# The last sums of a mixture-of-experts step: sample tile as half rows, part of the sums on TensorE, reads in another order

**Profile.** The page is one execution under the profiler, slowest core; times in us unless marked ns, Lnnn a source line. Parts: engine busy times, 40 slices in busy tenths (PEclk is TensorE's granted clock), DMA queues, the critical chain, the costliest instruction groups (busy, mean ns, idle before and its releaser), DMA issues.

```text
span 1223.5 us, 18540 instructions
## 1 busy us (share of the span) xinstructions
PE 1106.1 (90%) x6014; PEld 811.6 (66%) x6014; DVE 903.4 (74%) x1333; ACT 642.7 (53%) x770; POOL 181.9 (15%) x185
## 2 busy tenths in 40 slices
PE   5999999999989999799999999999999999999700
PEld 3899999865444454467777777777777777777500
DVE  4422443365956777579899999989989888888878
ACT  4332221332421233257787777777777777777501
POOL 1000000000110110112222222222222222221102
PEclk9999999998879999899999999999999999999855
DMA  9542221436974143689999999999999999998996
GB/s 341 188 133 80 80 80 40 157 98 202 315 276 132 44 138 120 235 325 381 380 388 391 391 384 385 387 387 381 373 381 383 373 381 379 375 375 314 352 360 210
DMA packets 86545, 339.34 MB, mean 277 GB/s; under 512 B 12561, under 2 KB 36129, under 8 KB 59122
## 3 DMA queue, kind: packets, MB, share of 16 engines
q1 hardware_dynamic: 70130, 301.16, 67.2%
q0 software_dynamic: 16384, 37.78, 8.8%
HBM read 317.00 MB, written 42.86 MB: 294 GB/s over the span
## 4 chain that ended last, share of the span: by engine, by line
PE 46%; DMA 32%; DVE 14%; ACT 6%; issue 2%; SPq 1%; DVEq 0%; POOL 0%; POOLq 0%; ACTq 0%
DMA arena<-in_w_exp_down 28%; PE ps L1828 11%; DVE down_lo L1648 4%; PE ps L2259 4%; PE ps L2067 4%; ACT down_hi L1120 4%; PE ps L2238 3%; PE ps L2239 3%; PE ps L2240 3%; PE ps L1821 2%; PE ps L2242 1%; PE ps L2105 1%; PE ps L2226 1%; DMA arena<-expert_rows 1%; PE ps L2140 1%
## 5 line engine op out<-in xcount | busy, mean ns | idle before, releaser
L1653 DVE TENSOR_TENSOR gu_lo<-w_gu,gu_hi 128x2048 fp32r<-128x2048 f32 (+1 forms) x128 | 258.7, 2022 | 6.4 <-ACT gu_hi L1114 1.1
L1114 ACT ACTIVATE gu_hi<-w_gu 128x2048 fp32r<-128x2048 f32 (+1 forms) x128 | 217.9, 1703 | 0.0
L1648 DVE TENSOR_TENSOR down_lo<-arena,down_hi 128x2048 fp32r<-128x2048 f32 x64 | 146.7, 2293 | 58.0 <-ACT down_hi L1120 58.0
L2238 PE MATMUL ps<-gu_hi,xT_hi 128*112 128x512 f32 x448 | 182.8, 408 | 3.3 <-DVE xT_lo L1658 2.2
L2239 PE MATMUL ps<-gu_lo,xT_hi 128*112 128x512 f32 x448 | 177.9, 397 | 0.0
L2240 PE MATMUL ps<-gu_hi,xT_lo 128*112 128x512 f32 x448 | 177.3, 396 | 0.0
L1120 ACT ACTIVATE down_hi<-arena 128x2048 fp32r<-128x2048 f32 x64 | 122.7, 1918 | 64.0 <-DMA arena<-in_w_exp_down 56.1
L814 POOL DMA_INDIRECT expert_rows<-arena,row_idx x64 | 69.1, 1079 | 356.2 <-ACT arena L1159 340.1
L2259 PE MATMUL ps<-down_hi,actT_hi 128*112 128x512 f32 x256 | 106.6, 416 | 5.5 <-DVE actT_lo L1643 5.5
L807 POOL DMA_INDIRECT arena<-h_rows,token_idx x64 | 80.6, 1259 | 203.1 <-PE ps L2226 156.1
L1828 PE MATMUL ps<-w_hi,hT_hi 128*128 128x300 f32 x352 | 105.6, 300 | 1.4 <-DVE w_lo L1231 1.4
(11 more groups left out here) (310 smaller groups left out, 1989.8 us busy)
## 6 DMA issues: line engine op xcount, KB each, us to landing
w_gu<-in_w_exp_gate SPq DMA_DIRECT2D x64, 1024.0 KB
w_gu<-in_w_exp_up SPq DMA_DIRECT2D x64, 1024.0 KB
arena<-in_w_exp_down SPq DMA_DIRECT2D x64, 1024.0 KB
arena<-in_w_ada SPq DMA_DIRECT2D x16, 1024.0 KB, 6.9
arena<-in_w_in SPq DMA_DIRECT2D x12, 1200.0 KB, 5.6
arena<-expert_rows SPq DMA_DIRECT2D x9, 1024.0 KB, 13.4
arena<-in_w_ada_first SPq DMA_DIRECT2D x4, 2048.0 KB, 16.2
arena<-expert_rows SPq DMA_DIRECT2D x4, 2048.0 KB, 13.0
```

Source lines behind the costliest of these rows:

```text
L1114: a.activation(gu_hi[b % RING][:, :, ks], w_gu[b % U][:, :, ks], ACT.Copy).then_inc(s_ghi, 1)
L1648: v.tensor_tensor(down_lo[:, :, :], w_dn[b % RING], down_hi[:, :, :].bitcast(F32), ALU.subtract).then_inc(s_dlo, 1)
L1653: v.tensor_tensor(gu_lo[b % U][:, :, ks], w_gu[b % U][:, :, ks], gu_hi[b % RING][:, :, ks].bitcast(F32), ALU.subtract).then_inc(s_glo, 1)
L2238: pe.matmul(out, x_hi, gu_hi[r][:, :, k], start=(k == 0), stop=False)
```

**Starting point.**

- median of 3 runs: 1227.92 us (1221.09 to 1228.33)
- the profiled execution: 1225.67 us, span 1223.5 us
- TensorE, VectorE, ScalarE busy: 90%, 74%, 53% of the span
- all DMA queues: 339.34 MB, mean 277 GB/s
- the last expert product ends: about 1160 us
- the last operation of VectorE ends: 1220.4 us

**Computes.**

```python
def _moe(h, ...):
    ...
    w = w / jnp.sum(w, axis=-1, keepdims=True) * ROUTED_SCALE
    routed = _routed_experts(xf, idx, w, w_exp_gate, w_exp_up, w_exp_down)
    shared = _swiglu(xf, w_sh_gate, w_sh_up, w_sh_down)
    return (routed + shared).reshape(b, t, d)

def _layer(x, c, ...):
    ...
    f = _moe(h, w_router, router_bias, w_exp_gate, w_exp_up, w_exp_down,
             w_sh_gate, w_sh_up, w_sh_down)
    x = x + g2 * _rms_norm(f, norm_post_ffn)
```

**Change tried.** The sample tile of 64 rows of 1024 is handled at the end as 128 half rows of 512: all of its reads, sums and its store. Its sum of squares is then in two halves, which TensorE adds and spreads with one small product by a matrix `pairs`. The gate rows of the sample tokens are laid out once in DRAM (`gate_rows`) and read back as half rows. For the four prompt tiles TensorE adds the shared row and the two middle ranks in PSUM by three products with the identity for each half row, and VectorE adds the PSUM result in one operation. The last down weights are now issued ahead of the low ranks; the low ranks come in the order 0, 1, 2, sample, 3, the shared rows ahead of tile 3's; middle and high ranks in the order 2, 0, 1, sample, 3 instead of 2, 3, 1, sample, 0; the middle ranks no longer wait for all low sums, and the residual is read ahead of all high ranks. Some buffers lie elsewhere.

```diff
-LAST_ORDER = (2, 3, 1, 4, 0)
+LAST_ORDER = (2, 0, 1, 4, 3)
+HALF = D // 2
...
+        ON_PE = (2, 0, 1, 3)
+        SUM_BANK = {2: 4, 0: 6, 1: 0, 3: 2}
...
+            by_rank_halves = expert_rows.rearrange("(k n) (c d) -> (n c) k d", n=N, c=2)
...
             load_down(last * U + RING, RING, True)
+            load_down(last * U + 3, 3, True)
             sp.wait_ge(s_free, last * U + 2)
-            for t in range(2):
+            for t in range(3):
                 sp.wait_ge(s_gu, last * U + (t + 1))
                 rank_rows(ranks_low[t], 0, 4, t)
-            load_down(last * U + 3, 3, True)
-            for t in range(2, NT):
-                if t == 2:
-                    sp.wait_ge(s_gu, last * U + 3)
-                else:
-                    sp.wait_ge(s_add, t - 2)
-                rank_rows(ranks_low[t], 0, 4, t)
+            sp.wait_ge(s_dlo, last * U + 3)
+            rank_rows(ranks_low[PT], 0, 4, PT)
             sp.wait_ge(s_gu, last * U + 4)
-            for rows, buf in kept(N, shared):
-                sp.dma_start(buf, rows).then_inc(s_bcg, 16)
+            kept_again(N, shared, shared_again[PT], s_bcg)
+            sp.wait_ge(s_add, 1)
+            rank_rows(ranks_low[3], 0, 4, 3)
             sp.wait_ge(s_free, last * U + 4)
-            sp.wait_ge(s_dlo, last * U + 3)
             for t in LAST_ORDER:
-                sp.wait_ge(s_add, (5, 4, 3, 4, 5)[t])
+                sp.wait_ge(s_yb[t], 16)
+                if t == 3:
+                    sp.wait_ge(s_add, 2)
                 rank_rows(ranks_mid[t], 4, 2, t)
+            sp.wait_ge(s_add, 3)
+            kept_again(0, x1, x1_again[PT], s_fx)
             sp.wait_ge(s_y, last * U + U)
             sp.wait_ge(s_tick, 1)
-            for n, t in enumerate(LAST_ORDER):
-                sp.wait_ge(s_add, NT + n + 1)
+            for t in LAST_ORDER:
+                sp.wait_ge(s_yb[t], 32)
                 rank_rows(ranks_high[t], 6, 2, t)
-                if n == 1:
-                    for rows, buf in kept(0, x1):
-                        sp.dma_start(buf, rows).then_inc(s_fx, 16)
...
+                if t == PT:
+                    o.then_inc(s_ssi, 1)
+                    a.wait_ge(s_sy, PAIRED)
+                    o = a.activation(ss[:, 3, t:t + 1], ps[:, PAIR_BANK, 0:1], ACT.Copy)
...
+            def product_sum(t, done):
+                to = ffn_sum[t].rearrange("p (c n) -> p c n", c=2)
+                v.wait_ge(s_sy, NT + 1 + ON_PE.index(t) + 1)
+                mark(v.tensor_tensor(to, to, ps[:, SUM_BANK[t]:SUM_BANK[t] + 2], ALU.add), s_add, done)
...
             for n, t in enumerate(LAST_ORDER):
-                middle_ranks(t, NT + n + 1)
+                if t in ON_PE:
+                    product_sum(t, NT + n + 1)
+                else:
+                    middle_ranks(t, NT + n + 1)
...
+            def add_rows(t, row, start, stop):
+                for half in range(2):
+                    o = pe.matmul(ps[:, SUM_BANK[t] + half], ident, row[:, half * 512:half * 512 + 512], start=start, stop=stop)
+                return o
+
+            pe.wait_ge(s_bcg, 16 * (SB + 2 + 2 + 2))
+            for t in ON_PE:
+                if SUM_BANK[t] == 2:
+                    pe.wait_ge(s_ya, last * U + (U + 1))
+                add_rows(t, shared[:, t], True, False)
+            for t in ON_PE:
+                pe.wait_ge(s_yb[t], 32)
+                add_rows(t, ranks_mid[t][:, 0], False, False)
+                add_rows(t, ranks_mid[t][:, 1], False, True).then_inc(s_sy, 1)
+            pe.wait_ge(s_ssi, NT + 1)
+            pe.wait_ge(s_add, NT + 1)
+            pe.matmul(ps[:, PAIR_BANK, 0:1], pairs, ss[:, 3, PT:NT], start=True, stop=True).then_inc(s_sy, 1)
```

More of the change, by code:

```diff
@@ L174, in hybrid_step @@
                 ret_norm_b, gla_norm_w, w_out, w_router, router_bias, w_exp_gate, w_exp_up, w_exp_down, w_sh_gate,
-                w_sh_up, w_sh_down, consts, w_ada_first, y_prompt, y_sample, ret_p, gla_p, ret_s, gla_s, mod_rows, h2_rows, expert_rows, kept_rows):
+                w_sh_up, w_sh_down, consts, w_ada_first, y_prompt, y_sample, ret_p, gla_p, ret_s, gla_s, mod_rows, h2_rows, expert_rows, kept_rows, gate_rows):
     ctx = ExitStack()
@@ L351, in hybrid_step @@
         slot_w = sb("slot_w", [P, U])
[L353 to L356, removed]
+        COLS = [D] * PT + [HALF]
+        ranks_low = [region(a, 4, COLS[t]) for t, a in enumerate((GU_AT[0], GU_AT[1], GU_AT[2], GU_AT[0], WORK0 + W_COLS[0]))]
+        ranks_mid = [region(a, 2, COLS[t]) for t, a in enumerate((HT0, XT0, WORK0 + W_COLS[0] + W_COLS[1], ST0 + D, XT0 + 2 * D))]
+        ranks_high = [region(a, 2, COLS[t]) for t, a in enumerate((ST0 + W_COLS[0], MOD0, MOD0 + 2 * D, _consts["dret"][0], HB0))]
+        ffn_sum = [region(a, COLS[t]) for t, a in enumerate((HB0 + 2 * D, POS0, _consts["dret_s"][0], WORK0, ST0))]
+        shared_again = [shared[:, t] for t in range(PT)] + [region(PROJ0 + 9 * D, HALF)]
+        x1_again = [x1[:, t] for t in range(PT)] + [region(PROJ0 + 4 * D, HALF)]
+        assert 2 * D + D <= HB0 - XT0
         assert HB0 + 3 * D <= WORK0 and POS0 + D <= XT0
         sq2 = region(WORK0 + 8 * D, D)
-        bcg2 = [region(WORK0 + W_COLS[0] + W_COLS[1] + 2 * SPLIT * FF, D), region(HT0 + 2 * SPLIT * FF, D)]
+        bcg2 = [region(WORK0 + W_COLS[0] + W_COLS[1] + 2 * SPLIT * FF, D), region(HT0 + 2 * SPLIT * FF, HALF)]
         assert WORK0 + W_COLS[0] + W_COLS[1] + 2 * SPLIT * FF + D <= HT0 and HT0 + 2 * SPLIT * FF + D <= ST0
@@ L461, in hybrid_step @@
         s_sgu = sem("shared_gate_up")
-        s_ssi = sem("shared_silu")
+        s_ssi = sem("shared_silu_and_sample_square_halves")
         s_sm = sem("shared_act")
@@ L465, in hybrid_step @@
         s_shte = sem("shared_actT")
-        s_sy = sem("shared_psum")
+        s_sy = sem("shared_psum_and_tail_sums")
         s_sye = sem("shared_ready")
@@ L515, in gla_sample_out @@
             return ps[h // 2 * NS:(h // 2 + 1) * NS, GO_BANK[h % 2], h * DV:(h + 1) * DV]
+        ON_PE = (2, 0, 1, 3)
+        SUM_BANK = {2: 4, 0: 6, 1: 0, 3: 2}
+        PAIR_BANK = SUM_BANK[2]
+        pairs = K("selp")
+        PAIRED = NT + 1 + len(ON_PE) + 1
         block = ctx.enter_context(nc.Block())
@@ L641, in _ @@
             sp.wait_ge(s_mst, 32)
+            for c in range(2):
+                gates = mod_row[1, 1:NCOND, 2 + c].unsqueeze(1).broadcast_to([SB, SS, 512])
+                sp.dma_start(gate_rows.rearrange("(b s) (c n) -> b s c n", s=SS, c=2)[:, :, c], gates).then_inc(s_bcg, 16)
             sp.dma_start(bc2[:, 2].rearrange("p (c n) -> p c n", n=512), mod_row[1, 0:1, 0:2].broadcast_to([P, 2, 512])).then_inc(s_bc2, 16)
@@ L716, in _ @@
             sp.dma_start(bcg2[0].rearrange("p (c n) -> p c n", n=512), mod_row[1, 0:1, 2:4].broadcast_to([P, 2, 512])).then_inc(s_bcg, 16)
-            for b in range(SB):
-                sp.dma_start(bcg2[1][b * SS:(b + 1) * SS].rearrange("p (c n) -> p c n", n=512),
-                             mod_row[1, 1 + b:2 + b, 2:4].broadcast_to([SS, 2, 512])).then_inc(s_bcg, 16)
+            sp.wait_ge(s_bcg, 16 * (SB + 2))
+            sp.dma_start(bcg2[1], gate_rows.rearrange("t (c n) -> (t c) n", c=2)).then_inc(s_bcg, 16)
             last = last_turn(sp)
@@ L725, in _ @@
             by_rank = expert_rows.rearrange("(k n) d -> n k d", n=N)
+            by_rank_halves = expert_rows.rearrange("(k n) (c d) -> (n c) k d", n=N, c=2)
             def rank_rows(to, first, k, t):
-                sp.dma_start(to[0:ROWS[t], 0:k], by_rank[t * P:t * P + ROWS[t], first:first + k]).then_inc(s_yb[t], 16)
+                rows = by_rank[t * P:t * P + P, first:first + k] if t < PT else by_rank_halves[2 * SEQ:2 * N, first:first + k]
+                sp.dma_start(to[:, 0:k], rows).then_inc(s_yb[t], 16)
@@ L730, in _, with kept_again @@
+            def kept_again(first, buf, sample, s):
+                sp.dma_start(buf[:, 0:PT], kept_rows[first:first + SEQ, :].rearrange("(t p) d -> p t d", p=P)).then_inc(s, 16)
+                sp.dma_start(sample, kept_rows[first + SEQ:first + N, :].rearrange("t (c n) -> (t c) n", c=2)).then_inc(s, 16)
             load_down(last * U + RING, RING, True)
+            load_down(last * U + 3, 3, True)
             sp.wait_ge(s_free, last * U + 2)
-            for t in range(2):
+            for t in range(3):
@@ L750, in _ @@
             sp.wait_ge(s_y, last * U + U)
             sp.wait_ge(s_tick, 1)
-            for n, t in enumerate(LAST_ORDER):
-                sp.wait_ge(s_add, NT + n + 1)
+            for t in LAST_ORDER:
+                sp.wait_ge(s_yb[t], 32)
                 rank_rows(ranks_high[t], 6, 2, t)
-                if n == 1:
-                    for rows, buf in kept(0, x1):
-                        sp.dma_start(buf, rows).then_inc(s_fx, 16)
             for n, t in enumerate(LAST_ORDER):
                 sp.wait_ge(s_fin, n + 1)
-                sp.dma_start(tok_rows(y_prompt, y_sample, t), ranks_high[t][0:ROWS[t], 1]).then_inc(s_out, 16)
```

(48 more changed lines are left out.)

**Effect.** About level: a run takes 0.36% less time than it did.

Over 22 runs each, the kernel after takes 1219.68 us in the median (1214.18 to 1224.91), the one before 1225.01 us (1216.51 to 1229.68). The ratio is 0.9964, with a 95% interval of 0.9948 to 0.9980: faster by 0.2 to 0.5%. The profiled execution has a span of 1218.4 us, 5.1 us less.

What follows compares the result with a forecast made beforehand. DMA bounds the end until about 1204 us, VectorE close behind. High ranks start near 1191 instead of 1194 us, their steps take 24 instead of 26.5, pair sum returns about 1: some 5 us less, 1222.5 us, range 1214 to 1231.

Steps and rivals of the forecast that it cites:

- The forecast's own terms, 3 us and 2.5 us less 1 us: Tail: high ranks start near 1191 instead of 1194 us, their steps take 24 instead of 26.5, pair sum returns about 1.
- DMA bounds the start of the high ranks: Before the high ranks: most of some 14 us of VectorE work saved lies ahead of them, but their reads must land.
- The start of the high ranks, forecast 3 us sooner: VectorE's first high-rank step: near 1191 instead of 1194 us, as 22.4 MB at 400 GB/s from 1136 us land then.
- The sums were to be ready: TensorE's 24 products before the high ranks: starting at 1163 us, sums ready near 1188 us, just in time.
- The rate that the 64-row reads cost: Sample tile's reads: DMA falls from 410 to 333 and 331 GB/s; 128 rows bring 4 to 6 us back.
- The last steps: High and normalising steps at the end: 24 instead of 26.5 us, with about 0.6 us off each sample operation.
- the pair sum: Sample tile's sum of squares in two halves at the end: adding them gives back about 1 us of the gain.
- The strongest way to the other side: TensorE's clock stays at half through all 24 products, ending near 1204 us; median about 1236; slower by over 1%: 0.06.
- The forecast's 6 us of work at half clock: TensorE's restart before the sums: clock 0.50 for some 6 us of work, then 1.00, as in an earlier restart.

**Why the prediction was right in its time, and which steps of it missed.**

**The main cause.** What makes the kernel faster is the sample tile as 128 half rows: with it alone the tail, counted from the issue of the third-last block's down weights (the mark), ends at +101.09 instead of +107.42 us, 6.3 us sooner (time ratio 0.9953, 0.9922 to 0.9983). Of these, 2.9 us come from DMA: the read of the first middle ranks took 11.10 instead of 14.41 us, since no 64-row read at 203 GB/s stood in front of it. Three middle sums of the sample tile on half as many columns give 1.6 us, the last steps 1.9 us.

The rest of the change gives 3.7 us back: the full change ends at +104.83. The new order of the reads, with the moved down weights and buffers, costs 5.9 us on top of the half rows (+106.98, ratio 1.0003). With the low ranks of tile 3 put back ahead of the shared rows, 2.5 of the 5.9 us were gone (+104.45); the rest fits the low reads' start 3.2 us later and the residual ahead of the high ranks, which were not tried alone. TensorE's sums win 2.2 us back in the new order, and cost 5.1 us in the old one (+106.20). That the half rows alone beat the whole change is read from the traces, one of the half rows and two of the whole; the intervals of the time ratios overlap.

**The time.** A median 5.4 us under the 1227.92 us first measured was forecast, at 1222.5 us; the medians of 22 runs are 5.3 us apart, at 1219.68 us. That agreement is partly luck. The forecast's own terms, 3 us and 2.5 us less 1 us, make 4.5 us. The tails of the two traces differ by 2.6 us, and in a second trace of the changed kernel the tail was the same within 0.1 us; the kernel before was traced once. The other 2.7 us between the medians have no mark that shows them: kernels that are the same up to the tail reach it between 1106 and 1115 us, and the changed kernel, timed again in 10 runs, came out at 0.9975 (0.9944 to 1.0006). A tail of 2.6 us would be a ratio of 0.9979, inside both intervals. That the early part brings nothing is likely and not proven.

**DMA bounds the start of the high ranks, so most of VectorE's saving is lost.** Right. Of the 14 us of VectorE work saved, some 11.5 us lie ahead of the high ranks (eight adds of 1.24 us and three half-row operations), and the start of these moved by 0.7 us (+77.84 to +77.10). VectorE waited 15.0 us for low ranks and 5.0 us for TensorE's sums. These sums bound the start nearly as hard as the reads: they were forecast 3 us ahead of the first high ranks and ended 2.7 us ahead of them (1187.84 and 1190.6 us), and the last add that reads them ended 1.5 us ahead. With the residual read behind two high reads, VectorE waited for no high read, but the products took 1.5 us longer and the start was at +77.29.

**The start of the high ranks, forecast 3 us sooner.** This step missed: it came 0.7 us sooner. A slip hides in it: 22.4 MB at 400 GB/s take 56 us, which from 1136 us gives 1192 and not 1191, so 2 us sooner. And two of its terms:

- The reads were taken to flow from 20 us after the mark, as before. The low reads were issued at +20.9 instead of +17.6, and DMA was all but idle (share 0.26) in the five microseconds up to +22.4. The forecast had priced the later issue at 2.4 us but left it out of the sum of the bytes; the issue came 3.2 us later. The rate made up for a part: 22.5 MB went at 413 GB/s, and the first high ranks were there at +77.0.
- The sums were to be ready 72 us after the mark and were at +74.3, because the shared rows, which are read behind three prompt tiles' low ranks and the sample's, came 5 us later (+51.9) than forecast. The products then took 22.4 us, less than the 25 us forecast.

**The rate that the 64-row reads cost.** Right, and the size was at the upper end: 4 to 6 us were forecast. With the half rows alone, where the reads began as before, all reads had ended some 6 us sooner from the mark (about +89.7 to +83.6); in the full change 5.4 us sooner, though they began later. In the kernel before DMA moved 203 GB/s at full share during the sample's low read and 406 right after; in the changed one 401 to 419 in every stretch from 1136 us to the end of the reads.

**The last steps, 24 us plus 1 us for the pair sum instead of 26.5.** 24.6 us were measured. A half-row operation took 0.69 us against 1.23, so 0.54 us are saved, not 0.6; and the pair sum cost nothing, as VectorE had other tiles to work on: its wait before the last tile's scaling is 0.78 us, where 0.52 was waited before. The Trainium skill, "VectorE: DVE Perf Modes", section "The TRN2 errata — SBUF-src ops pay a fixed extra latency per instruction", gives (N + 151) / 0.96 ns for an fp32 add of N columns. That makes 691 ns at 512 and, as an estimate, 1224 ns at 1024 columns, and this trace agrees:

```profile
L1748 DVE TENSOR_TENSOR arena<-arena 128x1024 f32<-128x1024 f32 x4 | 4.9, 1225 | 1.6 <-DMA arena<-expert_rows 1.5
L1736 DVE TENSOR_TENSOR arena<-arena,ps 128x1024 f32<-128x1024 f32 x4 | 4.9, 1221 | 5.1 <-PE ps L2332 5.0
...
L1748 DVE TENSOR_TENSOR arena<-arena 128x512 f32<-128x512 f32 x1 | 0.7, 691 | 0.0
```

(Groups of VectorE from 1176 us to the end of the kernel after: shapes and count, busy us, mean ns, idle before and its releaser. The second reads one operand from PSUM.)

**The clock.** The strongest way to the other side, half clock through all 24 products with an end near 1236 us, did not come. TensorE began them at 1165.4 us after 8 us of rest, at a granted clock of 0.50, and had 0.92 from 1168 to 1170 us and 1.00 from 1170 us on. The forecast's 6 us of work at half clock came from one stretch of the kernel before; after another rest there, TensorE worked some 11 us, from 342 to 354 us, at 0.50. The rows of the changed kernel:

```profile
1165.40:1168.00 2.60, 2.57 (x3) 1.17 (x4) 0.00 (x0) 0.00 (x0) 0.50 (x1) 0.50 1.02 419
1168.00:1170.00 2.00, 2.00 (x6) 0.89 (x5) 0.00 (x0) 0.00 (x0) 0.00 (x0) 0.92 1.04 418
1170.00:1172.00 2.00, 2.00 (x6) 0.90 (x5) 0.83 (x1) 0.00 (x0) 0.00 (x0) 1.00 1.03 420
...
1178.00:1188.00 10.00, 9.85 (x23) 3.99 (x22) 5.47 (x7) 0.00 (x0) 0.00 (x0) 1.00 1.03 421
```

At full clock a product of 512 columns is two records, and 23 records fill 9.85 us: 0.86 us for one product, as forecast. What made the half clock last longer or shorter stays open.

**What was not seen.** The forecast took the parts as one sum and did not ask what each would do alone. The half rows shorten a chain that VectorE and DMA share; the sums on TensorE replace 15 us of VectorE adds by 22 us of products in the same place of the chain; and a later first read shifts everything behind it on a queue that is then full.

**What to carry to other kernels.**

Read a short tile as more and shorter rows until it covers all 128 partitions: here a 64-row read of 1 MB halved the rate of all DMA while it ran, 203 instead of 406 GB/s, and every read queued behind it came later. Moving adds to another engine helps only if that engine is through sooner than the one it relieves: 24 full-precision products in a row took longer than the twelve adds they replaced, and paid only once VectorE had been made to wait for reads anyway. When reads keep DMA full to the end, what counts is when the first is issued and which one the next engine needs first; a bundle of three such changes should be measured part by part, since here one part alone was better than the whole.

**What the runs showed that was not expected.**

- A DMA share of 1.02 does not say that DMA moves all it can: at that share it moved 203 GB/s (64 partitions) and 420 GB/s (128 partitions) within 6 us.
- The same 24 products took 22.41, 22.87, 23.51 and 23.90 us in four traces. TensorE had rested 8.0, 8.8, 9.0 and 9.5 us before them, in the same order; four traces do not show that the one makes the other. The half clock held for about 3 us of work in the first and for about 6 us in the last:

```profile
1164.00:1166.00 2.00, 2.00 (x3) 0.67 (x2) 0.07 (x1) 0.00 (x0) 0.00 (x0) 0.50 1.04 424
1166.00:1168.00 2.00, 2.00 (x6) 0.88 (x5) 2.00 (x1) 0.00 (x0) 0.00 (x0) 0.96 1.03 414
```

  (stretches of the kernel with the residual behind two high reads, whose products begin at 1160.03 us).
- VectorE's add of 128x1024 took 1.22 us with one operand in PSUM as well as with both in SBUF (1221 and 1225 ns on average).
- The marks of the tail repeat within 0.1 us between two traces of one kernel, though their 24 products differed by 0.5 us, while the time at which the tail begins differs by 3 us; over all the traces of nearly the same kernel by nearly 10 us. A change of the tail by 2 us is seen in the trace better than in 10 runs, as long as TensorE's products do not bound it.
